# GpSimd's weight subtractions in four parts, and the norm's four diagonals as one product

### What does this kernel compute?

```python
def rms_norm(x, g):
    xf = x.astype(jnp.float32)
    y = xf * lax.rsqrt(jnp.mean(xf * xf, axis=-1, keepdims=True) + NORM_EPS)
    return (y * g.astype(jnp.float32)).astype(x.dtype)

def squared_relu_mlp(u, w1, w2):
    return jnp.square(jax.nn.relu(u @ w1)) @ w2

def reference(x, ...):
    h = x
    for layer in range(DEPTH):            # DEPTH = 2
        u = rms_norm(h, norm_mix[layer])
        if layer % 2 == 0:
            mix = hybrid_mixer(u, ...)    # RG-LRU branch and latent attention
        else:
            mix = nsa_mixer(u, ...)       # sparse attention, 16 heads
        h = h + mix
        h = h + squared_relu_mlp(rms_norm(h, norm_mlp[layer]), mlp_w1[layer], mlp_w2[layer])
    return h
```

### What was edited?

`split_low` issues four subtractions of 512 columns each, with one count on `ready` after the last. `diagonals` issues one tensor_tensor product of 128x512 (the identity repeated four times, by the four columns of the reciprocal root, each repeated 128 times) that raises its count by 4. The subtractions made outside `split_low` (the first piece of the program, and one piece during layer 0's attention) stay as they are.

```diff
             def split_low(t, p):
 
                 k = p % 4
                 pool.wait_ge(split_hi, t * 4 + (p + 4))
-                nc.gpsimd.tensor_tensor(W_lo[:, k, :], W_raw[:, k, :], W_hi[:, k, :].bitcast(F32), ALU.subtract
-                                        ).then_inc(ready, 1)
+                for j in range(4):
+                    x = slice(j * HALF, (j + 1) * HALF)
+                    last = nc.gpsimd.tensor_tensor(W_lo[:, k, x], W_raw[:, k, x], W_hi[:, k, x].bitcast(F32), ALU.subtract)
+                last.then_inc(ready, 1)
...
                 if half:
                     dve.wait_ge(n_bc, q)
-                for t in range(4):
-                    V_.tensor_scalar(ND[k == 2][:, t, :], ident, rsd[:, 4 * half + t:4 * half + t + 1], None, ALU.mult
-                                     ).then_inc(n_dg, 1)
+                V_.tensor_tensor(ND[k == 2][:], ident.unsqueeze(1).to_broadcast([P, 4, P]),
+                                 rsd[:, 4 * half:4 * half + 4].unsqueeze(2).to_broadcast([P, 4, P]), ALU.mult).then_inc(n_dg, 4)
```

### Where does the old version spend its time?

One profiled execution on the slowest core, in us unless ns is written; L12 is line 12 of the kernel. 1 busy time (PEld: TensorE's weight loads), 2 busy tenths in 40 slices (PEclk: granted clock), 3 DMA queues, 4 the chain that ended last, 5 costly groups with the idle time before them and its releaser, 6 DMA issues. The chain is left out here.

```text
span 2654.0 us, 38084 instructions
## 1 busy us (share of the span) xinstructions
PE 2546.1 (96%) x14128; PEld 2068.1 (78%) x14128; DVE 1820.3 (69%) x2858; ACT 1132.6 (43%) x2191; POOL 1144.1 (43%) x810
## 2 busy tenths in 40 slices
PE   8999889999998999999988899999999999999999
PEld 5778667888887778877877788888787888777787
DVE  6654745567778999873049766666647677799993
ACT  4526544243334334322135566666614333434331
POOL 5242666234444444442127444444523444434441
PEclk8999999999999999999988899999999999999999
DMA  4010002224343544230333423222132333354431
GB/s 166 32 48 32 1 1 111 84 76 168 139 163 123 206 145 168 80 127 32 100 94 84 131 53 83 74 53 53 35 127 77 142 153 149 127 208 147 166 132 64
DMA packets 90974, 275.78 MB, mean 104 GB/s; under 512 B 9879, under 2 KB 38935, under 8 KB 76135
## 3 DMA queue, kind: packets, MB, share of 16 engines
q1 hardware_dynamic: 87240, 255.18, 28.4%
q10 hardware_dynamic: 3552, 18.18, 1.8%
HBM read 197.50 MB, written 73.86 MB: 102 GB/s over the span
## 5 line engine op out<-in xcount | busy, mean ns | idle before, releaser
L1552 PE MATMUL ps<-U_hi,RH 128*128 128x512 f32 x912 | 357.7, 392 | 19.0 <-DVE HOB L856 11.6
L1556 PE MATMUL ps<-U_lo,RH 128*128 128x512 f32 x912 | 356.4, 391 | 0.0
L1557 PE MATMUL ps<-U_hi,RL 128*128 128x512 f32 x912 | 356.2, 391 | 0.0
L1027 POOL TENSOR_TENSOR RL<-RAW,RH 128x512 fp32r<-128x512 f32 x112 | 154.0, 1375 | 418.0 <-ACT RH L737 418.0
L737 ACT ACTIVATE RH<-RAW 128x512 fp32r<-128x512 f32 x280 | 175.5, 628 | 282.5 <-PE ps L1557 274.6
L1503 POOL TENSOR_SCALAR PX<-PX,rinv,GATE 128x640 f32<-128x640 f32 (+7 forms) x256 | 198.7, 788 | 209.8 <-DVE rinv L3271 209.8
L1552 PE MATMUL ps<-U_hi,W_hi 128*128 128x512 f32 (+2 forms) x656 | 263.0, 401 | 17.0 <-DVE U_lo L2773 11.4
L1552 PE MATMUL ps<-SH,RH 128*128 128x512 f32 x656 | 256.0, 390 | 7.2 <-DVE H L896 3.3
L1556 PE MATMUL ps<-U_lo,W_hi 128*128 128x512 f32 (+2 forms) x656 | 259.1, 395 | 0.0
L1557 PE MATMUL ps<-U_hi,W_lo 128*128 128x512 f32 (+2 forms) x656 | 259.1, 395 | 0.0
L1557 PE MATMUL ps<-SH,RL 128*128 128x512 f32 x656 | 255.3, 389 | 0.0
(11 more groups left out here) (387 smaller groups left out, 6062.7 us busy)
## 6 DMA issues: line engine op xcount, KB each, us to landing
W_raw<-in_pieces SPq DMA_DIRECT2D x30, 1024.0 KB, 5.1
RAW<-in_pieces SPq DMA_DIRECT2D x28, 1024.0 KB, 4.9
RAW<-in_pieces SPq DMA_DIRECT2D x56, 512.0 KB, 7.7
hid_d<-HOA SPq DMA_DIRECT2D x24, 1024.0 KB, 3.9
hid_d<-HOB SPq DMA_DIRECT2D x24, 768.0 KB, 5.4
RHA<-hid_d SPq DMA_DIRECT2D x12, 1024.0 KB, 5.1
RHB<-hid_d SPq DMA_DIRECT2D x12, 768.0 KB, 6.7
U_rawh<-hid_d SPq DMA_DIRECT2D x12, 768.0 KB, 4.8
```

The source lines that it names most:

```text
L1027: G_.tensor_tensor(ring(RL[i], n), quarter(n, (B22, B11)[i - 5]), ring(RH[i], n).bitcast(F32), ALU.subtract).then_inc(u_lop.sem, 1)
L1552: m = mm(o, a_hi, b_hi, start=first, stop=False, skip_group_check=again)
L1556: mm(o, a_hi, b_lo, start=False, stop=False, skip_group_check=again)
L1557: return mm(o, a_lo, b_hi, start=False, stop=last, skip_group_check=again)
```

### How long did it take before?

| | before |
|---|---|
| median time | 2648.98 us |
| profiled execution: time, span | 2655.79 us, 2654.0 us |
| PE busy | 2546.1 us (96% of the span) |
| DVE busy, POOL busy | 1820.3 us (69%), 1144.1 us (43%) |
| PE clock granted, mean of the span | 0.977 of full speed |
| POOL, cast of a piece L1321, 128x2048 | 28 times, mean 1966 ns |
| DVE, a diagonal L2663, 128x128 | 24 times, min 273, median 281, max 4634 ns |
| DVE, subtraction for the low part L2670, 128x512, both inputs in SBUF | median 684 ns, max 4443 ns |
| PE idle, ended by DVE's evacuation L3087, 515 to 540 us (layer 0) | 1.4 us, once |
| the same, 1995 to 2020 us (layer 1) | 1.7 us, once |

### Faster or slower?

Run time stayed within half a per cent, down by 0.42%.

Five executions of the changed kernel have a median of 2638.63 us (2638.16 to 2647.80) against 2648.98 us (2645.38 to 2651.90 over five): 10.35 us less, a ratio of 0.9958 with a 95% interval of 0.9942 to 0.9975 (6.6 to 15.4 us less).

A forecast was written before the change was run, and what follows sets the result against it. The prediction took PE, busy for 96% of the span, as the bound. It summed 2649.0 - 5 (norms) + 1 (attention tail) = 2645, and predicted 2644.5 us, between 2640 and 2650.

The forecast's parts named there:

- 5 of 5.8 us of PE's idle time come back: At the three norms, PE idles behind blocked DVE instructions for 5.8 us; shorter subtractions were to return about 5 us.
- An idle stretch costs PE its own length: At the norms, the cost was counted as PE's idle time only: 2.72, 1.65 and 1.4 us, 5.8 us in all.
- the term for the norms: The forecast's gain from shorter PE waits at the three norms: about 5 us.
- A part costs 1.264 us or more, about 1 us in the tail of the attention: Layer 1's attention tail: four parts take 5.06 against 4.61 us, delaying the probabilities about 0.5 us for each of two subtractions.
- The forecast's way to end slower: DVE and GpSimd alternate at every part, subtractions near 7 us, PE waits for W_lo or tail probabilities: 2656 us; slower, chance 0.05.
- The diagonals bring nothing: One product of about 0.68 us replaces four totalling 0.88 us, six times; PE waits for none, so no gain.
- The spread: Whole kernel: spread as before, 2645.4 to 2651.6 us, making the 0.2% bound (2643.7 us) a near thing.

### Why was the prediction wrong?

The main cause of the outcome is that DVE no longer stands blocked for the whole of a GpSimd subtraction beside the norms. Before, an addition of squares, 0.69 us by itself, took up to 4.25 us there, and what stood behind it in DVE's queue came late for PE. With four parts alone the kernel was 10.3 us faster (ratio 0.9961, 0.9946 to 0.9976), with parts only around the norms 8.8 us (0.9967, 0.9956 to 0.9978), and with the product of the diagonals alone no difference could be told (0.9993, 0.9984 to 1.0003). The direction and the place were forecast; the size was not: 4.5 us were forecast, 10.35 us measured, with a median of 2638.63 us, outside the range of 2640 to 2650 us. The stages where PE's waits changed account for 6.0 us of it; the other 4.35 us go with a higher granted clock, which isn't shown to come from the change.

- *5 of 5.8 us of PE's idle time come back.* Right. Idle time in the three norms fell by 1.38 + 2.06 + 1.66 = 5.10 us.
- *An idle stretch costs PE its own length.* This is the step that failed. It mis-sized the term for the norms: forecast 5 us, measured 7.20 us in the two profiled executions. In the middle norm, PE ran 3.4 us at half clock behind its 2.7 us of idle time and the reduction, so 1.7 us more came back there. That makes up 2.2 us of the 5.85 by which the forecast gain was short. Four kernels that kept a stall of 2.72 to 2.90 us had that stretch behind it, four with 0.59 to 0.79 us did not. Making whole only the eight subtractions of layer 1's in-projection, four of them beside this norm, with all others in parts, brought back idle time (2.80 us), half clock and 3.8 us together. In layer 0's norm the same happened in part of the kernels with whole subtractions there: two that idled 2.0 and 2.1 us (parts only away from the norms; the product alone) took 82.13 and 82.27 us for the stage, the kernel before, which idled 1.4 us, took 79.88 us, and those with parts 78.2 us. An execution like those two gains about 4 us in that norm, not the 1.64 us of the profiled pair.
- *A part costs 1.264 us or more, about 1 us in the tail of the attention.* Right: the two waits for the probabilities grew by 0.4 us each, the stage by 1.22 us (69.90 to 71.12, both at 0.95 of full clock). The forecast's way to end slower had each subtraction grow towards 7 us. In layer 0's mixer three did grow to 7.8 to 9.8 us, and PE's idle time there was the same within 0.2 us.
- *The diagonals bring nothing.* Right as far as the times tell: the interval of the product alone holds 0 and at most 4.2 us of gain. The four together took 0.69 us as one product in place of 0.88, and no PE instruction waits for them. Even the four that GpSimd had stretched to 8.7 us were off PE's path.
- *The spread.* The range was drawn as if the change only moved the time by the sum. Executions of one kernel differ by their clock: of the five after, four had 0.982 of full clock and took 2638.2 to 2639.0 us, the fifth had 0.978 and took 2647.8 us.

What stays open: norms and tail give 7.20 - 1.22 = 6.0 us, the profiled spans differ by 8.0 us, the medians by 10.35 us. The interval (6.6 to 15.4 us) begins just above that sum, and a drop of the clock in layer 0's norm, where an execution of the kernel before had one, would add 1.7 to 2.4 us to it. Executions of equal mean granted clock differ by about those 6 us: at 0.982 the four after took 2638.16 to 2638.95 us and three of the kernel before, timed beside the other kernels, 2644.76 to 2645.30; at 0.978 one after took 2647.80 us and five before 2652.62 to 2654.48. The mean clock is given to 0.001, so this is good to one or two microseconds. The rest goes with the clock, and it isn't shown that the change brings it: over their executions the mean was 0.9812 for the five after and 0.9800 for the six with parts alone, but 0.9791 for the twelve with the product alone, against 0.9780 for the 25 of the kernel before beside them. The traces show it in stages which the change hardly touches: from 280 to 480 us, the same work took 199.8 us before, 196.7 after and 192.0 with parts only elsewhere, with PE's idle time the same within 0.1 us; PE ran at half clock for 17, 10 and 0 us of it. The four traces with whole subtractions there took 196.5 to 199.8 us, the four with parts 192.0 to 196.7. Whether the parts also steady the clock there can't be told from one trace for each kernel; with parts only away from the norms the whole time gained at most 5.8 us, and 2.4 by the middle of its interval.

The Trainium skill (SBUF — State Buffer, Who interferes with whom) says that a DVE instruction with two inputs in SBUF contends with a GpSimd instruction that reads SBUF, that one with at most one such input outside its two-port modes doesn't, and that whichever comes first holds the shared ports for the whole instruction. The traces agree: beside a subtraction the additions took 4.25 us, while the scaling that reads H and PSUM took its usual 0.73 us (begun at 1981.63 us, 0.4 us into a subtraction).

### What carries over to other kernels?

Where two engines take turns at a resource by whole instructions, the length of one instruction on the engine off the path is a wait on the path, even when its total work has slack; cutting it in two was nearly enough here (7.4 us faster, against 8.8 with four, which the intervals of 5 to 10 and 6 to 12 us don't tell apart), and it only pays where an instruction of the other engine stands before something that PE needs. Make the cut at those places alone: four parts also in the attention's tail cost 0.8 to 1.5 us of its stage, between traces of the same clock there (70.11 against 69.18 to 69.30 us at 0.98, 71.12 to 71.41 against 69.90 at 0.95), though the whole times don't show this loss. And price an idle stretch of PE with the clock right behind it: look at the granted clock of the next few microseconds before you write down its length as its cost.

### What was not expected of the hardware?

- A stall of PE of 2.72 to 2.90 us ahead of the MLP-to-layer-1 norm's reduction was followed by 3.4 us at 1.2 GHz in four kernels of four, and 0.59 to 0.79 us there weren't in four of four. So were 2.0 and 2.1 us in layer 0's norm. Stalls of 1.4 us there and of 1.6 to 1.8 us in the last norm (three kernels) were not. One such stall, of 2.32 us, stands in all eight kernels later in the same stage; 3.4 us at 1.2 GHz begin 0.1 to 1.4 us behind it. Before:

```profile
1202.41 0.70 PE L1552 MATMUL ps<-W_hi,U_hi 128*128 128x512 f32 x1 [2.32 <-DVE U_lo L2670]
```

- What a cut instruction loses depends on what DVE does beside it: four parts of 512 columns take 5.0 us when DVE leaves GpSimd alone and 6.3 us when they alternate around the norms, against 4.6 and 4.9 for one of 2048. In layer 0's mixer, where DVE's instructions beside it are longer (2.2 and 3.3 us), it was 7.8, 9.3 and 9.8 us against 5.4 to 5.5.
